# A gather ring of 8 rows, and the ninth row's 8 KB holding one block of the query weights

## The chip, the cores and the metric

The kernel runs on one core of a Trainium2 chip, as one program. The time is device microseconds (us) from the start of the program to its end, and the figure compared is the median of several executions. One execution was also recorded by the hardware profiler; all rows below come from that one.

## The reference

One decoder layer over 1024 tokens of width 1024, all in float32. First comes a mixer, which is retention and gated DeltaNet side by side between an input and an output projection. Then comes PEER: each token picks 128 experts out of 16384, and each expert contributes one scalar times a vector.

```
x = x + mixed @ w_out[l]                      # the mixer
h2 = _rmsnorm(x, ln2_w[l])
x = x + _peer(h2, peer_wq[l], peer_keys[l], peer_u[l], peer_v[l])
...
q = (xb @ wq).reshape(PEER_BLOCK, PEER_HEADS, 2, PEER_HALF)     # 8 heads x 2 halves
s = jnp.einsum('thpd,hpkd->thpk', q, sub_keys).astype(jnp.float32)
...                                            # top 16 of each half, then top 16 of their sums
act = jax.nn.gelu(jnp.einsum('tkd,td->tk', u_tab[ids], xb).astype(jnp.float32), approximate=False)
return jnp.einsum('tk,tkd->td', (gate * act).astype(xb.dtype), v_tab[ids])
```

## The kernel before

The tokens are worked on in eight chunks of 128, n = 0 to 7. Each engine runs its own instruction stream, written out in program order. In every stream two kinds of work are interleaved: the mixer and the routing of coming chunks, and the PEER steps of the present one.

**PEER steps.** A chunk has 64 steps (`PAIRS`), so the program has 512. One step needs two gathers. A gather is one indirect DMA that GpSimd (POOL) issues at L420. It brings 128 rows of u and v, 8 KB each and 1 MB together, into one row `uv[i % RING]` of a ring. The number of the gather is i, and step s owns gathers 2s and 2s+1. VectorE (DVE) forms the 128 dot products with u at L1022. ScalarE (ACT) makes gelu at L746 and the diagonal matrices at L752. TensorE (PE) multiplies these with v into `y_ps` at L445, one step later in its own program order, and raises `v_used`. That gives both rows of the step back. POOL waits for it before it may issue gather i:

```
if i >= RING:
    pool.wait_ge(v_used, (i - RING) // 2 + 1)
else:
    pool.wait_ge(*consumed(LAST_EARLY[i]))
```

**Weights.** The weights are 26 blocks of 1 MB: 14 of the input projection, 4 of the output projection, 8 of the PEER query. The query blocks are used in four pairs, here called q0 to q3; "the last block" is the second half of q3. SyncE (SP) loads the blocks in order at L387. Chunk 0 takes all 26, and the ring is empty then, so they go round eleven places: the two buffers `wbuf` and the nine ring rows. From chunk 1 on only the two `wbuf` take turns, and a load waits until PE has used the block before it in that buffer. Input blocks are loaded for chunks 0, 1, 2, 4 and 6; chunks 2, 4 and 6 (`"first"`) project the next chunk (`"second"`) along with their own. So after the last block of chunks 1, 3 and 5 SP goes on to input blocks, and after that of chunks 2, 4 and 6 to the output blocks of the next chunk, behind a wait for a stored result. PE uses the blocks at L494 and L502 (and L524 for a part of chunk 0). The last block of a chunk is used while PE's stream already alternates with PEER steps; behind it come the scores of the sub-keys (L537) and a copy of the activations (L702).

**In chunk 0** a gather into ring row i also waits until the last weight block that lay in that row is used (`LAST_EARLY`).

Of the kernel before, what the change touches and what calls it, by code (L numbers as in the profile page):

```python
# [22 lines left out]
KT = D // P  # L23
SEQ = 1024
NCH = SEQ // P
# [3 lines left out]
WB = 256  # L29
IN_BLOCKS, OUT_BLOCKS, Q_BLOCKS = 14, 4, 8  # L30
BLOCKS = IN_BLOCKS + OUT_BLOCKS + Q_BLOCKS
# [2 lines left out]
PAIRS = SLOTS // 2  # L34
STEPS = NCH * PAIRS
LAG = 1
RING = 9
DIAGS = 6
DOTS = 16
LEVELS = 7  # L40
# [4 lines left out]
KIND = ["start", "alone"] + ["first", "second"] * ((NCH - 2) // 2)  # L45

GROUPS = [[(0, 2), (2, 4), (4, PH)] if n == 0 else [(0, 4), (4, PH)] for n in range(NCH)]

EARLY = ["w0", "w1"] + [f"uv{i}" for i in (7, 8, 0, 1, 2, 3, 4, 5, 6)]
BUFFER = [EARLY[k % len(EARLY)] for k in range(BLOCKS)]  # L50


IN_NAMES = ("gk", "gq", "gv", "rqk", "rv", "rg", "gz")
# [62 lines left out]
def last_fills():  # L116


    places = []
    for n, kind in enumerate(KIND):  # L120
        if kind == "start":
            places += [None if name in LATE_NAMES else PLACE[n, name] for name in IN_NAMES]
        elif kind != "second":
            places += [PLACE[n, name + "+" * (kind == "first")] for name in IN_NAMES]
        places += [PLACE[n, name] for name in ("out0", "out1", "q0", "q1", "q2", "q3")]
    return places


LAST_FILL = last_fills()
BUFFER += [f"w{k % 2}" for k in range(BLOCKS, 2 * len(LAST_FILL))]  # L130


def earlier(k):

    return max((i for i in range(k) if BUFFER[i] == BUFFER[k]), default=None)


def loads_of(buffer, k):

    return sum(b == buffer for b in BUFFER[0:k + 1])  # L140


LAST_EARLY = {i: max((k for k, b in enumerate(BUFFER) if b == f"uv{i}"), default=None) for i in range(RING)}

# [59 lines left out]
def build(nc, x, w, w_ab, keysT, uv_tab, cols, rows, head_rows, tables, rope, qdec, small, out):  # L204
    with ExitStack() as ctx:
        def sb(name, shape, dt=F32):
            return ctx.enter_context(nc.sbuf_tensor(name, [P, *shape], dt))

        def sem(name):
            return ctx.enter_context(nc.semaphore(name))  # L210
# [20 lines left out]


        wbuf = [sb(f"wbuf{i}", [KT, WB]) for i in range(2)]
        acc = [sb(f"acc{i}", [D]) for i in range(2)]
        rowbuf = sb("rowbuf", [D])
        actT = sb("actT", [KT, P])
# [48 lines left out]

        uv = [sb(f"uv{i}", [2, D]) for i in range(RING)]
        h2 = [sb(f"h2_{i}", [2, D]) for i in range(2)]
# [26 lines left out]
        const_in, x_loaded, y_stored = sem("const_in"), sem("x_loaded"), sem("y_stored")  # L314
        start_up = sem("start_up")
        w_loaded = [sem(f"w_loaded{i}") for i in range(2)]
        w_free = sem("w_free")
        early_loaded = [sem(f"early_loaded{i}") for i in range(RING)]
        uv_loaded = [sem(f"uv_loaded{i}") for i in range(RING)]

# [5 lines left out]
        def event(name, n, i=0):  # L326

            return S[name], n * per_chunk[name] + i + 1
# [23 lines left out]
        def consumed(k):  # L352

            if k % 2 == 0:
                return w_free, k // 2 + 1
            if LAST_FILL[k // 2] is None:
                return late_made, k // 2 - 2
            return full, LAST_FILL[k // 2] + 1

        def weight_home(k):  # L360

            i = int(BUFFER[k][-1])
            if BUFFER[k][0] == "w":
                return wbuf[i][:, :, :], w_loaded[i]
            return uv[i][:, :, :].rearrange("p z (k c) -> p (z k) c", c=WB), early_loaded[i]
# [4 lines left out]
        @block.sync  # L370
        def _(sp):
            sp.dma_start(rowbuf[:, :], x[0]).then_inc(x_loaded, 16)
            for dst, src in ((tab[:, :, :], tables), (lnT[:, :, :], cols[:, 0:2 * KT].rearrange("p (z k) -> p z k", z=2)),
                             (w_ab_sb[:, :, :], w_ab), (headsb[:, :], head_rows.partition_broadcast(P)),
                             (conv_w[:, :, :], cols[:, 2 * KT:].rearrange("p (c j) -> p c j", j=4))):
                sp.dma_start(dst, src).then_inc(const_in, 16)

            loads = [0]

            def weights(blocks):  # L380
                for b in blocks:
                    k = loads[0]
                    loads[0] += 1
                    if earlier(k) is not None:
                        sp.wait_ge(*consumed(earlier(k)))
                    into, loaded = weight_home(k)
                    sp.dma_start(into, w[b]).then_inc(loaded, 16)  # L387

            for n in range(NCH):
                c = Chunk(n)  # L390
                if c.kind == "first":
                    sp.dma_start(x_ahead, x[n + 1]).then_inc(ahead_loaded, 16)
                if c.kind != "second":
                    weights(range(IN_BLOCKS))
                if n >= 2:
                    sp.wait_ge(y_stored, 16 * (n - 1))
                sp.dma_start(acc[n % 2][:, :], x[n]).then_inc(x2_loaded, 16)
                weights(range(IN_BLOCKS, BLOCKS))
                if n + 1 < NCH and KIND[n + 1] != "second":
                    sp.wait_ge(*event("h2T", n, 1))  # L400
                    sp.dma_start(rowbuf[:, :], x[n + 1]).then_inc(x_loaded, 16)
# [3 lines left out]
        def _(pool):  # L405
# [4 lines left out]
            for step in range(STEPS):  # L410
# [3 lines left out]
                for j in range(2):  # L414
                    i = 2 * step + j
# [3 lines that stand above are left out]
# [8 lines left out]
        def _(pe):  # L427
# [44 lines left out]
            def weight_block():  # L472
                k = blk[0]
                blk[0] += 1
                at_, loaded = weight_home(k)
                pe.wait_ge(loaded, 16 * loads_of(BUFFER[k], k))
                return at_
# [940 lines left out]
```

## Time and profile before

| what | value |
|---|---|
| median of 3 executions | 3224.86 us (3212.75, 3224.86, 3225.95) |
| the profiled execution | 3213.71 us, of which 3211.9 us are the span from the first to the last instruction |
| busy share of the span | PE 75%, DVE 64%, ACT 37%, POOL 35% |
| moved by DMA | 1266.29 MB, mean 394 GB/s |
| gathers | 1024 of 1 MB, 81.4% of the time of the 16 DMA engines |
| weight loads | 166 of 1 MB (146 into `wbuf`, 20 into ring rows) |

No engine is busy all the time, and the DMA engines nearly are. A busy share is a mean over stages with different limits, so it says where to look first and not what a change is worth.

### The profile page before, as it was taken

What the parts mean: (1) busy time and instruction counts of PE and PEld (TensorE: products, weight loads), DVE (VectorE), ACT (ScalarE), POOL (GpSimd) and SP (SyncE); (2) the same over time, 40 slices, a digit from 0 to 9 for tenths busy, and PEclk for the clock granted to TensorE, in tenths of its full rate; (3) what the DMA queues carried; (4) which work ended last, traced back from release to release, by engine and by line L of the source; (5) the groups of instructions that cost most, each with busy time, mean ns of one, the idle gap of its engine ahead of it and who ended that gap; (6) DMA issues with size and microseconds to landing.
All of it is one profiled execution on the core that took longest, in us unless ns stands there. A gap on an engine that the chain in (4) does not pass through costs nothing.

```text
span 3211.9 us, 36177 instructions
## 1 busy us (share of the span) xinstructions
PE 2421.8 (75%) x12528; PEld 1407.8 (44%) x12528; DVE 2066.2 (64%) x5346; ACT 1176.7 (37%) x3387; POOL 1134.4 (35%) x1030
## 2 busy tenths in 40 slices
PE   7878678996885678997776677898778567765555
PEld 6764256762461245663453134674345124521111
DVE  4265764667658874667748884566856986486444
ACT  2132533344333532435332533335433343233222
POOL 0033332234324443334433343333433343344442
PEclk9888799998897899998988799998898688877777
DMA  8279989999999999999999999999999999999998
GB/s 332 72 303 414 402 307 400 368 419 420 385 402 414 421 413 417 407 421 421 421 403 399 421 421 409 420 418 421 421 411 389 421 421 413 421 397 422 422 421 337
DMA packets 176439, 1266.29 MB, mean 394 GB/s; under 512 B 20096, under 2 KB 20096, under 8 KB 23808
## 3 DMA queue, kind: packets, MB, share of 16 engines
q0 software_dynamic: 147456, 1073.81, 81.4%
q1 hardware_dynamic: 26928, 183.84, 14.0%
q10 hardware_dynamic: 1872, 6.33, 0.5%
q8 instruction: 99, 1.62, 0.2%
q14 instruction: 84, 0.69, 0.1%
HBM read 1259.71 MB, written 4.19 MB: 394 GB/s over the span
## 4 chain that ended last, share of the span: by engine, by line
PE 42%; DMA 30%; DVE 18%; ACT 8%; issue 2%; POOL 1%; ACTq 0%; POOLq 0%; DVEq 0%
DMA uv<-uv_tab,ids 23%; PE y_ps L445 14%; PE bank L502 12%; DVE uv L1022 9%; PE bank L494 8%; DMA wbuf<-w 6%; PE bank L509 2%; ACT diag L752 2%; PE y_ps L524 1%; PE bank L702 1%; DVE area L1279 1%; DVE area L1073 1%; ACT actT L780 1%; PE bank L537 1%; POOL uv L420 1%
## 5 line engine op out<-in xcount | busy, mean ns | idle before, releaser
L420 POOL DMA_INDIRECT uv<-uv_tab,ids x1024 | 1133.9, 1107 | 2047.7 <-PE y_ps L445 1689.3
L1022 DVE CUSTOM_DVE_ANT_0 uv<-uv,h 128x1024 f32<-128x1024 f32 x1024 | 1231.5, 1223 | 723.2 <-DMA uv<-uv_tab,ids 718.3
L445 PE MATMUL y_ps<-uv,diag 128*64 128x512 f32 x4096 | 1203.1, 720 | 549.9 <-ACT diag L752 527.5
L445 PEld LDWEIGHTS y_ps<-uv,diag 128*64 128x64 f32 x4096 | 291.3, 157 | 1225.7 <-ACT diag L752 750.2
L746 ACT ACTIVATE gelu<-dots 128x2 f32<-128x2 f32 x512 | 103.5, 202 | 1279.0 <-DVE dots L1022 1278.3
L502 PE MATMUL bank<-actT,wbuf 128*128 128x128 f32 x2688 | 352.8, 295 | 61.4 <-DMA wbuf<-w 46.6
L502 PEld LDWEIGHTS bank<-actT,wbuf 128*128 128x128 f32 x2688 | 339.2, 209 | 113.6 <-issue 65.3
L752 ACT ACTIVATE diag<-gated,gelu 128x64 f32<-128x64 f32 x1024 | 300.7, 340 | 59.0 <-ACT gelu L746 0.8
L742 ACT ACTIVATE gated<-smalls,gate 128x64 f32<-128x64 f32 x1024 | 293.7, 335 | 7.8 <-DVE acc L1036 7.8
L494 PE MATMUL bank<-wbuf,actT 128*128 128x256 f32 x960 | 227.6, 391 | 19.9 <-DMA wbuf<-w 17.1
L494 PEld LDWEIGHTS bank<-wbuf,actT 128*128 128x128 f32 x960 | 181.7, 194 | 89.8 <-issue 41.3
L509 PEld LDWEIGHTS bank<-arena 128*128 128x128 f32 x1216 | 150.4, 198 | 96.7 <-issue 56.4
L509 PE MATMUL bank<-arena 128*128 128x128 f32 x1216 | 168.8, 290 | 23.6 <-DVE arena L1211 12.3
L1275 DVE MAX8 area<-arena 128x8 f32<-128x128 f32 (+1 forms) x384 | 78.6, 272 | 77.6 <-ACT arena L774 76.4
L746 ACT ACT_TABLE_LOAD x93 | 119.3, 1283 | 1.6
L774 ACT ACTIVATE arena<-bank 128x512 f32<-128x512 f32 x64 | 38.0, 595 | 199.9 <-PE bank L502 169.5
L1279 DVE FIND_INDEX8 area<-area,arena 128x8 uint32<-128x128 f32 (+1 forms) x384 | 99.6, 279 | 0.0
L494 PE MATMUL bank<-wbuf,actT_ahead 128*128 128x256 f32 x384 | 88.9, 384 | 0.0
L1073 DVE SCALAR_TENSOR_TENSOR area<-conv_in,conv_w,area 128x128 f32<-128x128 f32 x288 | 82.1, 347 | 2.5
L1022 DVE DVE_READ_ACCUMULATOR2_ANT dots<- 128x1 f32 x1024 | 83.4, 81 | 0.0
L494 PEld LDWEIGHTS bank<-wbuf,actT_ahead 128*128 128x128 f32 x384 | 71.3, 190 | 25.1 <-issue 16.2
L774 ACT ACTIVATE conv_in<-bank 128x512 f32<-128x512 f32 x24 | 14.4, 598 | 184.0 <-PE bank L502 184.0
(212 smaller groups left out, 1918.9 us busy)
## 6 DMA issues: line engine op xcount, KB each, us to landing
wbuf<-w SPq DMA_DIRECT2D x146, 1024.0 KB, 9.5
uv<-w SPq DMA_DIRECT2D x20, 1024.0 KB, 18.4
uv<-uv_tab,ids POOLq DMA_INDIRECT x1024, 13.9
acc<-x SPq DMA_DIRECT2D x8, 512.0 KB, 12.4
y<-acc ACTq DMA_DIRECT2D x8, 512.0 KB, 7.9
rowbuf<-x SPq DMA_DIRECT2D x5, 512.0 KB, 11.4
actT_ahead<-x SPq DMA_DIRECT2D x3, 512.0 KB, 15.7
keys_sb<-keysT ACTq DMA_DIRECT2D x1, 1024.0 KB, 17.0
```

What stands on the lines that cost most here:

```text
L420: nc.gpsimd.indirect_dma_start(out=uv[i % RING][:, :, :].rearrange("p z d -> p (z d)"), out_offset=None, in_=uv_tab, in_offset=bass.Indire ...
L445: done = mm(y_ps[z][64 * j:64 * j + 64, :], diag[:, i % DIAGS, :], uv[i % RING][:, 1, 512 * z:512 * z + 512], start=(s % PAIRS == 0), stop ...
L494: last = mm(b[:, WB * half_:WB * half_ + WB], src[:, k, :], wb[:, k, :], start=(k == 0), stop=(k == KT - 1))
L502: last = mm(b[:, o:o + P], wb[:, k, P * i:P * i + P], src[:, k, :], start=(k == 0), stop=(k == KT - 1))
L509: last = mm(b[:, P * h:P * h + P], lhs[:, h, :], rhs[:, h, :], start=True, stop=True)
L742: made = A(gated[:, step % 2, j, :], stack, ACT.Copy, scale=gate[n % 2][:, j, pair:pair + 1])
L746: A(gelu[:, step % 2, :], dots[:, d0:d0 + 2], ACT.Gelu).then_inc(S["gelu"], 1)
L752: made = A(diag[:, (2 * step + j) % DIAGS, :], gated[:, step % 2, j, :], ACT.Copy, scale=gelu[:, step % 2, j:j + 1])
L1022: V.tensor_tensor_reduce(out=u, in0=u, in1=h2[n % 2][:, j, :], scale=1.0, scalar=0.0, op0=ALU.mult, op1=ALU.add, accum_out=dots[:, i % DOT ...
L1073: last = V.scalar_tensor_tensor(dst, src, conv_w[:, i, j:j + 1], dst, ALU.mult, ALU.add)
L1275: last = V.max(vals(t)[:, o:o + 8], src(t))
L1279: last = V.max_index(index(t)[:, o:o + 8], vals(t)[:, o:o + 8], src(t))
```

## The change

The ring has eight rows in place of nine. The 8 KB per partition of the ninth become a tensor `kept`. The last block of the query weights is loaded into it once, in chunk 0, and SP skips its load in chunks 1 to 7. The other blocks of chunk 0 go round ten places in place of eleven, and from chunk 1 on the two `wbuf` take turns over 25 blocks (11 for a "second" chunk) in place of 26 (12).

```
-RING = 9
+RING = 8
...
-EARLY = ["w0", "w1"] + [f"uv{i}" for i in (7, 8, 0, 1, 2, 3, 4, 5, 6)]
-BUFFER = [EARLY[k % len(EARLY)] for k in range(BLOCKS)]
+EARLY = ["w0", "w1"] + [f"uv{i}" for i in (6, 7, 0, 1, 2, 3, 4, 5)]
+BUFFER = [EARLY[k % len(EARLY)] for k in range(BLOCKS - 1)] + ["kept"]
...
-BUFFER += [f"w{k % 2}" for k in range(BLOCKS, 2 * len(LAST_FILL))]
+for n in range(1, NCH):
+    moved = BLOCKS - 1 - IN_BLOCKS * (KIND[n] == "second")
+    loaded = sum(b != "kept" for b in BUFFER)
+    BUFFER += [f"w{(loaded + i) % 2}" for i in range(moved)] + ["kept"]
...
-    return sum(b == buffer for b in BUFFER[0:k + 1])
+    return 1 if buffer == "kept" else sum(b == buffer for b in BUFFER[0:k + 1])
...
+        kept = sb("kept", [KT, WB])
...
-        w_free = sem("w_free")
+        w_free, kept_loaded = sem("w_free"), sem("kept_loaded")
...
+            if BUFFER[k] == "kept":
+                return kept[:, :, :], kept_loaded
...
+                    if BUFFER[k] == "kept" and k >= BLOCKS:
+                        continue
```

On POOL's queue the first gathers stand like this before (uv0 to uv8 are ring rows; `routed` says that the first experts are chosen, `w_free` and `bank_full` that a first or second half of a weight pair is used):

```order
L408 CAST iota_f<-ids0 128x16 [waits start_up]
L420 DMA uv0<-uv_tab,ids0 128x2048 [waits bank_full,routed]
L420 DMA uv1<-uv_tab,ids0 128x2048 [waits w_free]
...
L420 DMA uv7<-uv_tab,ids0 128x2048 [waits w_free]
L420 DMA uv8<-uv_tab,ids0 128x2048 [waits bank_full]
L420 DMA uv0<-uv_tab,ids0 128x2048 [waits v_used]
L420 DMA uv1<-uv_tab,ids0 128x2048 [waits v_used]
```

And with the change:

```order
L416 CAST iota_f<-ids0 128x16 [waits start_up]
L428 DMA uv0<-uv_tab,ids0 128x2048 [waits w_free,routed]
L428 DMA uv1<-uv_tab,ids0 128x2048 [waits bank_full]
...
L428 DMA uv7<-uv_tab,ids0 128x2048 [waits bank_full]
L428 DMA uv0<-uv_tab,ids0 128x2048 [waits v_used]
L428 DMA uv1<-uv_tab,ids0 128x2048 [waits v_used]
```

Eight gathers, not nine, stand ahead of the first that waits for PE. The very first now waits for `w_free` and not for `bank_full`: ring row 0 last held block 24, the first half of q3 (by `EARLY`), where it had held block 15 of the output projection.

On SP's queue this is the end of chunk 0's loads and the begin of chunk 1's before (`late_made` and `h2T` are events of chunk 0's mixer):

```order
L387 DMA wbuf0<-w 128x2048 [waits late_made]
L387 DMA wbuf1<-w 128x2048 [waits w_free]
L387 DMA uv7<-w 128x2048 [waits late_made]
L387 DMA uv8<-w 128x2048 [waits w_free]
L401 DMA rowbuf<-x 128x1024 [waits h2T]
L387 DMA wbuf0<-w 128x2048 [waits w_free]
L387 DMA wbuf1<-w 128x2048 [waits bank_full]
```

And with the change:

```order
L395 DMA uv6<-w 128x2048 [waits w_free]
L395 DMA uv7<-w 128x2048 [waits late_made]
L395 DMA uv0<-w 128x2048 [waits w_free]
L395 DMA kept<-w 128x2048
L409 DMA rowbuf<-x 128x1024 [waits h2T]
L395 DMA wbuf1<-w 128x2048 [waits bank_full]
L395 DMA wbuf0<-w 128x2048 [waits w_free]
```

The kept block's load waits for nothing. Chunk 1's first two loads wait for the two halves of q1 (blocks 21 and 20), where they waited for those of q2 (blocks 22 and 23).

## Rows read from the trace of the kernel before

**Rows 1.** The page: DMA busy tenths and rate in 40 slices, then the gathers' queue.

```profile
DMA  8279989999999999999999999999999999999998
GB/s 332 72 303 414 402 307 400 368 419 420 385 402 414 421 413 417 407 421 421 421 403 399 421 421 409 420 418 421 421 411 389 421 421 413 421 397 422 422 421 337
...
q0 software_dynamic: 147456, 1073.81, 81.4%
```

**Rows 2.** Windows of 20 us; ends: clock, DMA share, GB/s.

```profile
160.00:180.00 20.00, 18.63 (x194) 17.95 (x194) 14.45 (x71) 5.96 (x10) 0.00 (x0) 1.00 0.01 1
...
220.00:240.00 20.00, 16.58 (x92) 13.94 (x93) 17.32 (x50) 5.68 (x19) 4.58 (x5) 0.74 1.01 408
...
2820.00:2840.00 20.00, 15.01 (x118) 7.66 (x118) 13.59 (x54) 10.05 (x33) 11.26 (x10) 0.92 0.90 338
...
3040.00:3060.00 20.00, 10.23 (x34) 2.34 (x32) 9.95 (x17) 5.07 (x20) 9.26 (x9) 0.80 1.02 422
```

**Rows 3.** Waits over the whole span: total, times, longest.

```profile
POOL uv L420 <- PE y_ps L445: 1689.3, 444, 14.3
...
DVE uv L1022 <- DMA uv<-uv_tab,ids: 718.3, 464, 8.3
```

**Rows 4.** The gathers and all that touches `uv`: time from issue to landing.

```profile
DMA to landing us min/median/max: 4.7/13.9/33.8
```

**Rows 5.** Chain that ended last: some gather pieces (start, length).

```profile
965.23 8.23 DMA uv<-uv_tab,ids
...
1719.25 8.27 DMA uv<-uv_tab,ids
...
2471.01 7.33 DMA uv<-uv_tab,ids
...
2828.49 7.83 DMA uv<-uv_tab,ids
...
2996.65 15.78 DMA uv<-uv_tab,ids
```

**Rows 6.** The same chain: pieces of weight loads, first, last, and last blocks.

```profile
252.40 9.55 DMA wbuf<-w
...
535.54 8.04 DMA wbuf<-w
...
1277.27 8.97 DMA wbuf<-w
...
2030.06 9.03 DMA wbuf<-w
...
2797.89 9.06 DMA wbuf<-w
```

**Rows 7.** PE at the last block of chunks 1, 3, 5 (idle time before it).

```profile
543.62 1.60 PE L502 MATMUL bank<-actT,wbuf 128*128 128x128 f32 x12 [2.48 <-DMA wbuf<-w]
...
1286.29 2.00 PE L502 MATMUL bank<-actT,wbuf 128*128 128x128 f32 x11 [2.01 <-DMA wbuf<-w]
...
2039.13 2.05 PE L502 MATMUL bank<-actT,wbuf 128*128 128x128 f32 x16 [2.55 <-DMA wbuf<-w]
```

**Rows 8.** PE at both halves of q3 of chunk 7.

```profile
2807.09 6.56 PE L502 MATMUL bank<-actT,wbuf 128*128 128x128 f32 x32 [3.59 <-DMA wbuf<-w]
...
2815.45 3.84 PE L502 MATMUL bank<-actT,wbuf 128*128 128x128 f32 x32
```

**Rows 9.** PE at the start: q1, both halves of q3, the first PEER step.

```profile
163.89 7.31 PE L502 MATMUL bank<-actT,uv 128*128 128x128 f32 x64
...
185.71 7.31 PE L502 MATMUL bank<-actT,uv 128*128 128x128 f32 x64
...
198.31 5.30 PE L445 MATMUL y_ps<-uv,diag 128*64 128x512 f32 x16 [3.44 <-ACT diag L752]
```

**Rows 10.** POOL and DVE at the start: the first gather, the second dot product.

```profile
181.16 1.10 POOL L420 DMA_INDIRECT uv<-uv_tab,ids  x1 [179.92 <-DVE gate L1346]
...
194.40 1.23 DVE L1022 CUSTOM_DVE_ANT_0 uv<-uv,h 128x1024 f32<-128x1024 f32 x1 [3.10 <-DMA uv<-uv_tab,ids]
```

## The prediction

> **What bounds the kernel now.** I read the DMA line of the page first. Once the gathers run, the DMA engines are busy in nine tenths or more of nearly every slice, at up to 422 GB/s, and 81.4% of their time is gathers [rows 1]. In windows of 20 us this is sharper. In the last chunk, with nothing but PEER steps on the chip, a window shows a DMA share of 1.02 at 422 GB/s [rows 2]; I call that full, and at 421 GB/s a transfer of 1.049 MB costs 2.49 us. Of the 149 such windows between 200 and 3180 us, 40 stand at 415 GB/s or less, the first at 220 us, the last at 2820 us with 338 GB/s [rows 2]. Side by side they make 17 stretches; in those the DMA queues ran dry.
>
> The waits tell why. POOL waits 1689.3 us for PE's PEER products, in 444 waits: nearly every gather goes out when a ring row comes back, so the ring decides how many are on their way. DVE waits 718.3 us for gathers to land [rows 3]. A gather takes 4.7 us from issue to landing at best and 13.9 us in the median [rows 4]; the 9.2 us between are other transfers ahead of it.
>
> The chain of waits shows where a gather sets the end. In the PEER-only part it passes through gathers of some 15 us [rows 5], so there the full DMA queue is the bound. Around each chunk's projections it leaves the gathers: it runs over PE and 22 loads of weights of some 9 us, from 252.40 to 2797.89 [rows 6]. It comes back in four short gathers of 7.33 to 8.27 us, at 965, 1719, 2471 and 2828 us [rows 5]. These follow the last query block of chunks 2, 4, 6 and 7, where no input blocks follow; rows come free there while the DMA has little to do.
>
> **The change, part by part.**
>
> *Seven loads of 1 MB fall away.* SP's queue loses the last block of chunks 1 to 7. If the DMA were the bound throughout, this would give 7 × 2.49 = 17.4 us. I go by the places. In chunks 1, 3 and 5 this very load is on the chain (535.54, 1277.27, 2030.06) [rows 6], and PE waits for it 2.48, 2.01 and 2.55 us [rows 7]; together 7.0 us. In chunk 7 PE waits 3.59 us for the first half of q3, which is still loaded, and not at all for the second [rows 8]; I take chunks 2, 4 and 6 to be like it. The load saved there lies just before the dry stretch: the DMA only falls idle earlier. So I take −7.0 us, with bounds of 0 (PE's waits turn into others) and −17.4.
>
> *One row fewer on its way.* By POOL's wait, gather i needed `v_used` at (i−9)//2+1 and now needs (i−8)//2+1. For an odd i = 2s+1 both say that step s−4 is done. For an even i = 2s it was step s−5 and is now s−4. So the step that is returned used to send out 2s+1 and, ahead of time, 2s+2; now it sends 2s and 2s+1. Step s needs both, and its second gather now stands behind its first. With a full DMA queue that costs nothing, since the bytes are the same and the queue is one gather shorter. With an empty one step s is ready 2.49 us later. Behind POOL's wait stand only further gathers; who waits for them is DVE, then ACT, then PE, which frees the next row. The four short pieces of the chain cost 4 × 2.49 = 10.0 us. In the other 13 dry stretches the same 2.49 us would be 32.4 us, but there the chain runs over PE, DVE and weight loads, and a late gather counts only where their slack is used up; I choose two fifths of it, 13 us. The term is +23 us. Its bounds: 0, if two transfers ahead are always there, and 40 × 2.49 = +99.6, if every dry window has its own row-limited exit.
>
> *The start.* The first gather went out at 181.16, when the first experts were chosen [rows 10]. It now waits for the first half of q3 as well, which PE ends at about 185.71 + 7.31/2 = 189.4 [rows 9]: 8.2 us later, and all gathers behind it. The second landed in time for its dot product at 194.40 [rows 10], 1.23 us long; PE's first step came at 198.31, held by ACT [rows 9], some 2 us after it needed to. So the step moves by some 6 us. Against this, chunk 1's first two loads may start when q1 ends, at 171.2 [rows 9], and not after q2's halves; the DMA share is 0.01 then [rows 2], so 2 × 2.49 = 5.0 us of work moves into idle time. How much of that is given back I cannot read; I take +4 us, bounds 0 and +8.2.
>
> *At nothing:* the kept block's own load replaces one into a ring row in the start, waits for nothing, and PE needs it only at 189 us; by the same row of the DMA the queues are idle then. Should that cover fail, it would cost one transfer, 2.49 us.
>
> *Sum:* 3213.7 (the profiled execution: 3211.9 of span and 1.8 around it) − 7.0 + 23 + 4 = 3233.7 us. That execution lies 11 us under the median of the runs shown, 3224.86. By the one base the result is 3234, by the other 3245. I say **3240 us**. A difference under 0.5%, some 16 us, could hardly be told from no change.
>
> **Rule and row.** By the shortest row a gather needs 4.7 us in all and 2.49 us of it is transfer [rows 4, 2], so two on their way would keep the DMA full, and the 9.2 us above that in the median are 3.7 transfers more. The Trainium skill says the same in DMA: Bandwidth & Descriptors, section Anatomy of one DMA — SWDGE (gpsimd) path: about 2.0 us fixed plus bytes over 436 GB/s, which makes 4.4 us for a gather, an estimate by that page. By that rule eight rows are plenty, the ring's term is 0 and the change is a gain; the first rival is this. The trace agrees with the fixed part, not with the rest: the page counts transfers, and a ring row is also held while DVE, ACT and PE work on it, which is how 40 windows ran dry with nine.
>
> **The rivals.**
> - *The ring is deep enough (faster).* The place is every dry stretch: if the rows there are short because PE is late, and PE had slack left for the gathers, one row fewer costs nothing, all seven loads count, and the start's delay is paid by the early loads. 3213.7 − 17.4 = 3196 us. For it: 109 of 149 windows full. Against: the four short gathers on the chain. It decides where the ring's term is under some 2 us. Chance 0.13.
> - *Weights land sooner (no change).* Gathers and weights share the engines, so with a shorter gather queue a weight load lands earlier. If each of the 22 loads on the chain gets half a transfer, 1.2 us, back, that is 26 us: 3234 − 26 = 3208 us, 3219 on the other base. For it: 9 us a load, where a gather alone takes 4.7. Against: one gather fewer matters to a load only when few are queued. Chance 0.27.
> - *Every dry window pays (much slower).* 3213.7 − 7.0 + 99.6 + 4 = 3310 us. For it: DVE's 464 waits for gathers are spread over all chunks. Against: in the middle of the projections PE, not the gather, is on the chain. Chance 0.15.
> - That the change doesn't do what it says is out: SP's queue shows the seven loads missing and POOL's shows eight gathers ahead of the first wait.
>
> **How the numbers follow.** The likeliest case, a little slower, has 0.45 and a range of its own of 3222 to 3262 (term of the ring 10 to 40, both bases); about 0.10 of it lies within 0.5%. The first rival's 0.13 are 0.08 faster and 0.05 within the bound, since 17.4 us is barely 0.5%. The second's 0.27 are within. The third's 0.15 are slower. So faster 0.08, the same 0.42, slower 0.50. The range of 3206 to 3295 leaves out the lower half of the first rival and most of the third.
>
> **What would show it.** Right: SP's loads down from 166 to 159 and bytes read by 7.3 MB; a median landing near 11.4 us, one transfer less; no wait of PE at the last block of chunks 1, 3 and 5; the first gather near 189.4 us; the chain's short gathers at the four ends 2.5 us longer; windows at the 17 stretches lower than before, those in the last chunk still at 421 GB/s. Wrong: DVE's wait for gathers unchanged and dry stretches no deeper (the first rival); weight loads clearly under 9 us on the chain (the second); windows of the last chunk or of the routing under 415 GB/s, which were full (the third, or worse).

## The result and the profile after

The changed kernel takes **3264.06 us** (median of 4 runs, 3249.96 to 3265.59), the kernel before 3223.32 us beside it (4 runs): a ratio of 1.0123, 95% interval 1.0087 to 1.0159. It is slower by some 40 us. Forecast were 3240 us and slower with a chance of 0.50; the range, 3206 to 3295, holds the time. The sign was right, and so was the path by which a lost row costs time where the DMA has run dry. But the sum gave +20 us (−7, +23 and +4), half of what came; it was the width of the range that held the time. The ring's term was too small, since the prediction put the stretches with a full DMA queue at nothing.

The profiled execution took 3263.84 us, close to its median, and that of before 3213.71 us, close to the lowest of its own. Some 10 of the 50 us between the two traces are therefore scatter.

The page of the changed kernel answers to [rows 1]:

```profile
span 3262.0 us, 36170 instructions
...
DMA  8279989899999999999999999999999999989998
GB/s 314 84 281 416 385 315 404 354 416 405 384 370 405 411 406 414 396 418 406 421 406 373 408 422 408 400 412 421 407 407 375 410 411 403 422 359 406 421 422 341
...
q0 software_dynamic: 147456, 1073.81, 80.7%
q1 hardware_dynamic: 25920, 176.50, 13.3%
...
HBM read 1252.37 MB, written 4.19 MB: 385 GB/s over the span
```

The gathers are the same 147456 packets. Fewer bytes move (the loads' queue carried 183.84 MB before), and they take longer. The tenths of the DMA line hardly show that; the line of GB/s does, with six slices at 420 or more, where [rows 1] has sixteen.

The waits, total, times and longest, answer to [rows 3]:

```profile
POOL uv L428 <- PE y_ps L453: 1727.8, 458, 14.3
...
DVE uv L1030 <- DMA uv<-uv_tab,ids: 799.8, 508, 14.4
...
POOL uv L428 <- PE bank L510: 189.4, 1, 189.4
...
PE bank L510 <- DMA wbuf<-w: 38.1, 20, 4.8
```

DVE waits 81.5 us longer for gathers and 44 times more. POOL waits 38.5 us longer for rows. The third row is the new wait of the first gather, for a half of q3. The last row is what the change bought. Before, it was this:

```profile
PE bank L502 <- DMA wbuf<-w: 46.6, 25, 4.7
```

What the missing bandwidth amounts to can be read from windows of 20 us, as in the prediction: those between 200 us and the last 20 us of the span that stand at 415 GB/s or less, and of each the transfer time that it lacks, (421 − x) / 421 × 20 us. Before, 40 of 149 windows lacked 83.7 us in all. After, 57 of 152 lack 145.2 us. That is 61.5 us more idle DMA; the seven saved loads are 17.4 us less work; the difference, 44 us, is most of the 50 between the traces.

Where it is new can be seen in the last routing. Two windows of the kernel before, in which chunk 7's experts are chosen (columns as in [rows 2]: window, then PE, PEld, DVE, ACT and POOL busy, clock, DMA share, GB/s):

```profile
2900.00:2920.00 20.00, 12.78 (x38) 3.16 (x36) 19.45 (x36) 8.46 (x28) 9.12 (x7) 0.70 1.02 423
2920.00:2940.00 20.00, 10.18 (x38) 2.59 (x36) 9.64 (x17) 5.81 (x24) 11.67 (x12) 0.89 1.01 421
```

The same stage in the changed kernel, some 45 us later:

```profile
2940.00:2960.00 20.00, 10.56 (x32) 2.31 (x28) 19.41 (x47) 8.49 (x21) 9.61 (x8) 0.74 0.98 380
2960.00:2980.00 20.00, 9.77 (x34) 2.40 (x32) 12.34 (x21) 5.27 (x21) 10.93 (x10) 0.84 0.99 396
2980.00:3000.00 20.00, 10.94 (x32) 2.50 (x32) 9.87 (x16) 5.17 (x21) 8.60 (x9) 0.82 1.01 422
```

DVE is busy 19.4 of 20 us in the first row of each fence, with dot products and the choice of the best experts by turns. Rows are held longer there, since each waits for DVE: in the kernel before, from the landing of a gather to the end of its step on PE it is 12.3 us in the median for gathers that land from 2880 to 2900 us, 10.3 for the next 20 us, and 5.9 from 2960 us on, where PEER steps are alone. In this execution with nine rows the DMA stayed full through the stage; with eight it falls to 380 GB/s. Once routing is over it is full again at 422.

The chain of waits of the changed kernel shows that dip, and behind it the part with PEER steps alone:

```profile
2953.37 3.49 PE y_ps L453 x8
2956.86 0.74 issue
2957.61 0.95 POOL uv L428
2958.55 0.30 issue
2958.86 0.93 POOL uv L428
2959.79 0.61 issue
2960.40 1.77 POOL uv L428
2962.16 0.30 issue
2962.47 10.99 DMA uv<-uv_tab,ids
...
3125.74 12.52 DMA uv<-uv_tab,ids
```

PE gives rows back, POOL sends three gathers one behind the other, and the chain waits for the third. The last row is a gather in the PEER-only part: 12.52 us, where [rows 5] has 15.78. The queue there is a transfer or so (2.49 us) shorter and still full, at no cost.

### The profile page after: what moved, and what is told of

It is laid out like the page before. It is cut to its first block, busy times and chain, and to the rows that moved or that the text cites. A ratio compares the mean times of both kernels' runs of the same rounds, so it can differ in the third digit from the quotient of the medians.

```text
span 3262.0 us, 36170 instructions
## 1 busy us (share of the span) xinstructions
PE 2430.5 (75%) x12528; PEld 1405.2 (43%) x12528; DVE 2069.2 (63%) x5346; ACT 1176.4 (36%) x3387; POOL 1140.0 (35%) x1030
## 3 DMA queue, kind: packets, MB, share of 16 engines
q0 software_dynamic: 147456, 1073.81, 80.7%
## 4 chain that ended last, share of the span: by engine, by line
PE 40%; DMA 30%; DVE 16%; ACT 7%; issue 4%; POOL 3%; ACTq 0%; POOLq 0%; DVEq 0%
DMA uv<-uv_tab,ids 25%; PE y_ps L453 14%; PE bank L510 11%; DVE uv L1030 8%; PE bank L502 7%; DMA wbuf<-w 5%; POOL uv L428 3%; PE bank L517 2%; ACT diag L760 2%; PE y_ps L532 1%; DVE area L1081 1%; ACT actT L788 1%; PE bank L545 1%; PE bank L710 1%; ACT gelu L754 1%
## 5 line engine op out<-in xcount | busy, mean ns | idle before, releaser
L510 PE MATMUL bank<-actT,wbuf 128*128 128x128 f32 x2464 | 324.0, 295 | 51.2 <-DMA wbuf<-w 38.1
L510 PEld LDWEIGHTS bank<-actT,wbuf 128*128 128x128 f32 x2464 | 311.9, 209 | 99.7 <-issue 58.8
L517 PE MATMUL bank<-arena 128*128 128x128 f32 x1216 | 164.5, 285 | 24.1 <-DVE arena L1219 12.3
L1287 DVE FIND_INDEX8 area<-area,arena 128x8 uint32<-128x128 f32 (+1 forms) x384 | 99.6, 279 | 0.0
L477 PE MATMUL bank<-tab,rowbuf 128*128 128x128 f32 x168 | 32.5, 356 | 57.5 <-ACT rowbuf L935 38.6
```

The lines of the kernel that those rows point to most:

```text
L510: last = mm(b[:, o:o + P], wb[:, k, P * i:P * i + P], src[:, k, :], start=(k == 0), stop=(k == KT - 1))
L517: last = mm(b[:, P * h:P * h + P], lhs[:, h, :], rhs[:, h, :], start=True, stop=True)
L1287: last = V.max_index(index(t)[:, o:o + 8], vals(t)[:, o:o + 8], src(t))
```

## The experiments

The prediction's theory: one row fewer makes the gathers late at the exits of the dry stretches, and the kept block gives some of it back. The rivals: the rows never count and the start does the harm; only the step from an odd to an even number of rows counts (the prediction's own argument on POOL's waits, taken alone); the kept block is worth nothing. The ratios are to the kernel before on the same chip, over five rounds; the times in microseconds below are the ratio's distance from 1 times 3220.

**Eight rows alone, all loads made.** The kernel before with:

```diff
-RING = 9
+RING = 8
...
-EARLY = ["w0", "w1"] + [f"uv{i}" for i in (7, 8, 0, 1, 2, 3, 4, 5, 6)]
+EARLY = ["w0", "w1"] + [f"uv{i}" for i in (4, 5, 6, 7, 0, 1, 2, 3)]
```

> Ring of 8, no kept block (its 8 KB lie idle): all 166 loads are made, and the late weight blocks of chunk 0 lie in ring rows 4 to 7, so that the first gather waits for the first experts alone, as with nine rows. Theory A (a row on its way is worth a transfer at each way out of a dry stretch; the kept block is worth only PE's waits, 3 to 7 us): the ring's term alone, about +46 us on the kernel before, ratio 1.014. Theory B (the kept block gives its whole transfer time, 17.4 us, and the row costs that much more): +58 us, ratio 1.018. Theory C (the loss of the changed kernel is its start and the new order of loads, not the row): under +10 us, ratio 1.003.

> The ring of 8 with all loads once more, beside the same with the kept block, on one chip: the kept block's worth at eight rows, which the two runs with half of the chunks left unclear. If it is the whole transfer time, as at nine rows: this one 17 us over the other. If PE's waits at three blocks: 7 us. If it is lost at eight rows: none. The ring's term itself should repeat, ratio 1.011.

Measured: 3256.94 us, ratio 1.0109 (1.0088 to 1.0130), and again 3254.92 us, 1.0116 (1.0098 to 1.0133). The ring's term is +35 to +37 us, not +23; it is also less than the 46 and 58 that were expected of this run. Its windows lack 132.2 and 137.0 us, 48 to 53 more than before. Besides the row one thing differs: with fewer early places the last blocks of chunk 0 come round differently, and chunk 1's first loads go out at 167.47 us (180.49 before). That is earlier, so it doesn't explain the loss. The routing windows are dry in it too, without a kept block and with the early start:

```profile
2900.00:2920.00 20.00, 8.91 (x30) 1.95 (x28) 19.83 (x85) 4.99 (x20) 8.98 (x8) 0.84 1.02 422
2920.00:2940.00 20.00, 11.30 (x32) 2.57 (x28) 15.90 (x57) 8.00 (x21) 8.13 (x7) 0.70 0.99 399
2940.00:2960.00 20.00, 9.98 (x26) 2.23 (x28) 19.65 (x35) 7.89 (x23) 9.77 (x7) 0.73 0.98 385
```

**Eight rows and the kept block, the start mended.** The changed kernel with the early blocks in another order, so that the first gathers need no row of q3:

```diff
-EARLY = ["w0", "w1"] + [f"uv{i}" for i in (6, 7, 0, 1, 2, 3, 4, 5)]
+EARLY = ["w0", "w1"] + [f"uv{i}" for i in (5, 6, 7, 0, 1, 2, 3, 4)]
```

> The changed kernel with one edit: the late weight blocks of chunk 0 lie in ring rows 5 to 7, so the first gather no longer waits for the first half of q3. Theory A (the lag of the first PEER step, 4.4 us, is carried to the end): 4 us less than the changed kernel, ratio to the kernel before 1.011. Rival (a start delay is made good in the first dry stretch): no difference, 1.0123. Beside the ring of 8 with all loads the difference is the kept block alone: 3 to 7 us by A, 17 us by theory B.

> The other of the pair: ring of 8, kept block in all chunks, start mended. Ratio 1.0074 if the first comparison holds; 1.011, no better than with all loads, if the kept block is worth nothing at eight rows.

Measured: 3244.56 us, 1.0074 (1.0058 to 1.0090), and again 3248.36 us, 1.0103 (1.0086 to 1.0121). The two intervals barely touch. Against eight rows alone the kept block gives 0.35% and 0.13%, 11 and 4 us, 8 in the mean (12 and 7 us by the medians).

**The changed kernel once more**, beside other runs of before:

> The changed kernel itself once more, on the chip and beside the runs of the others: the start's term is the difference to the ring of 8 with the start mended (1.0074). If the start costs the 4 us by which the first step is late: ratio 1.0087. If the first comparison holds: 1.012, a start term of 16 us.

Measured: 3254.95 us, 1.0119 (1.0099 to 1.0139). The late start thus costs 0.16 to 0.49% at eight rows, 5 to 16 us, by differences whose own uncertainty is some 0.3%.

**Nine rows and the kept block; ten rows.** Neither fits into the memory. Both make room by leaving out the sub-keys: rows of a constant table take their place in the products with the queries (as many products), so other experts are chosen and the sub-keys' load of 1 MB falls away.

```diff
-        keys_sb = sb("keys_sb", [16, P])
+        key_rows = [tab[:, i, :] for i in (0, 1, 11, 12, 13, 14)]
...
```

with `RING = 9` in the changed kernel (and the order of before for the start), and with `RING = 10` and `EARLY` over rows 0 to 9 in the kernel before.

> Ring of 9 and the kept block together. Its 8 KB are those of the sub-keys, which are replaced by six of the constant tables (so other experts are picked, and the 1 MB of sub-keys is not loaded at the start): the same work otherwise. It shows the kept block alone at nine rows. Theory A: PE's waits at three last blocks, 3 to 7 us: 3216 to 3220 us, ratio 0.998. Theory B: 17.4 us, 3206 us, ratio 0.9946.

> Ring of 10, no kept block, all loads; the tenth row takes the 8 KB of the sub-keys, which are replaced by six of the constant tables (other experts are picked, 1 MB less is loaded at the start). Theory A: a row more takes a transfer from the ways out of dry stretches that are left, less than the ninth row was worth: -25 us, ratio 0.992, and fewer windows at or under 415 GB/s than 40. Parity theory (with an even number of rows both gathers of a step wait for the same earlier step, and that alone is what costs): no better than nine, ratio 1.00 or above.

Measured: nine and the kept block 3204.92 us, 0.9951 (0.9933 to 0.9968); ten rows 3206.26 us, 0.9954 (0.9938 to 0.9969). A tenth row still gives 15 us (20 against the control below); its windows lack 72.6 us. With nine rows the kept block is worth 16 us (21 against the control), about all of the seven transfers' 17.4.

**The control of those two**, the kernel before with the sub-keys left out in that way:

> The kernel before with the sub-keys replaced by six of the constant tables (other experts are picked, 1 MB less is loaded at the start), nine rows, all loads: the base of the two earlier runs with nine and ten rows that used the sub-keys' 8 KB. If that replacement is neutral, as both theories need: 3221 us, ratio 1.000. If other experts or the missing load account for the gain of those two runs: ratio 0.995.

Measured: 3224.10 us, 1.0016 (1.0000 to 1.0031). The replacement gains nothing, so both gains are the edits' own (0.62 and 0.65% against the control).

**Seven rows and the kept block.** The changed kernel with `RING = 7` and `EARLY` over rows 2, 3, 4, 5, 6, 0, 1:

> Ring of 7, kept block, start mended. Theory A (each row less deepens the dry stretches and makes new ones): the step from eight to seven costs more than the 36 us from nine to eight, say 50 us: 3295 us, ratio 1.023, with windows at or under 415 GB/s on more places than the mix stages. Parity theory (an even number of rows is what costs): no slower than eight rows, ratio 1.007.

Measured: 3323.95 us, 1.0339 (1.0321 to 1.0358): 76 to 85 us above eight rows with the kept block, where 50 were expected. An odd number of rows is no help, and ten rows were a gain on nine, so the parity rival falls. Of its windows 89 of 154 lack 215.1 us. Four windows of the last routing with seven rows:

```profile
2960.00:2980.00 20.00, 10.08 (x28) 2.46 (x30) 19.80 (x83) 5.07 (x20) 6.96 (x8) 0.72 0.97 374
2980.00:3000.00 20.00, 10.90 (x30) 2.44 (x26) 14.38 (x51) 7.81 (x20) 6.59 (x6) 0.68 0.89 374
3000.00:3020.00 20.00, 9.19 (x26) 2.02 (x24) 19.51 (x37) 7.14 (x21) 9.23 (x8) 0.74 0.97 378
3020.00:3040.00 20.00, 10.79 (x32) 2.68 (x32) 9.22 (x16) 5.50 (x23) 6.90 (x8) 0.76 1.00 402
```

and with ten:

```profile
2880.00:2900.00 20.00, 11.39 (x32) 2.60 (x30) 17.03 (x36) 9.66 (x20) 8.64 (x7) 0.71 1.01 422
2900.00:2920.00 20.00, 11.18 (x40) 2.62 (x40) 14.66 (x32) 6.34 (x25) 11.04 (x12) 0.91 1.02 422
```

Ten rows hold this stage full, eight lose two windows of it, seven all four of these. Nine are at the edge: they hold it in the kernel before and in the control, but in the execution with the kept block and in that with the late start (below) one window dips, here in that order:

```profile
2920.00:2940.00 20.00, 12.20 (x40) 2.70 (x36) 10.01 (x17) 5.07 (x20) 9.99 (x11) 0.83 1.00 411
...
2920.00:2940.00 20.00, 12.79 (x46) 2.79 (x42) 13.18 (x22) 6.33 (x25) 10.90 (x10) 0.86 0.99 404
```

The price of a row rises steeply from eight rows to seven.

**The kept block in some chunks only.** The mended kernel, with the block kept in chunks 1, 3 and 5, or in 2, 4, 6 and 7, and loaded in the others:

```diff
-    moved = BLOCKS - 1 - IN_BLOCKS * (KIND[n] == "second")
+    keeps = n in (1, 3, 5)
+    moved = BLOCKS - keeps - IN_BLOCKS * (KIND[n] == "second")
...
-    BUFFER += [f"w{(loaded + i) % 2}" for i in range(moved)] + ["kept"]
+    BUFFER += [f"w{(loaded + i) % 2}" for i in range(moved)] + ["kept"] * keeps
```

> Ring of 8 with the start mended; the kept block is used in chunks 1, 3 and 5 alone, where PE waited for its load; in chunks 2, 4, 6 and 7 it is loaded as before. The step of the prediction (a load saved just before a dry stretch gives nothing): all of the kept block's worth at eight rows is here, so the time is that with all chunks kept, ratio 1.007. The rival (each transfer saved gives its time wherever it lies): 3 of 7 parts of about 12 us, so some 7 us over it, ratio 1.0095.

> The other half: the kept block is used in chunks 2, 4, 6 and 7 alone, ahead of the dry stretches, and loaded as before in chunks 1, 3 and 5. The step of the prediction: nothing, so the time is that of eight rows with all loads, ratio 1.011. The rival: 4 of 7 parts of about 12 us, 7 us less, ratio 1.0088.

Measured: 3251.74 us, 1.0114 (1.0089 to 1.0139), and 3259.09 us, 1.0135 (1.0113 to 1.0157). Neither half is a gain on eight rows alone, and together they were one. The pair is inconclusive: the effects, some 4 to 11 us, are no larger than what separates two runs of one kernel here.

**The late start alone.** The kernel before with nine rows and all loads, its first gather sent back behind q3:

```diff
-EARLY = ["w0", "w1"] + [f"uv{i}" for i in (7, 8, 0, 1, 2, 3, 4, 5, 6)]
+EARLY = ["w0", "w1"] + [f"uv{i}" for i in (0, 8, 1, 2, 3, 4, 5, 6, 7)]
```

> The kernel before with one edit: ring row 0 holds the first half of q3 in chunk 0, as in the changed kernel, so that the first gather waits for it; nine rows, all loads. The start's term alone. The prediction's value: +4 us, ratio 1.001. If the whole delay of the first gather stays: 8 us, 1.0025. If the difference of the changed kernel to the mended one is the start: 14 us, 1.0044.

Measured: 3219.86 us, 1.0006 (0.9991 to 1.0020). The start does not explain 40 us; alone it costs between −3 and +6. Chunk 1's first loads are not early in this run (180.72 us), so it has the delay without what the prediction set against it.

## Why the prediction was right, and where its sum was not

**The four exits: right.** The prediction gave 2.49 us to each. The chain's pieces show it badly: they are 7.91, 8.68, 9.15 and 9.38 us in the changed kernel, where [rows 5] has 8.23, 8.27, 7.33 and 7.83, since a piece's begin moves too. The steps show it. Before, at the first of the four, PE does the step at 963.06 and then three more in one go (24 products, eight a step):

```profile
963.06 1.89 PE L445 MATMUL y_ps<-uv,diag 128*64 128x512 f32 x8
965.19 5.37 PE L445 MATMUL y_ps<-uv,diag 128*64 128x512 f32 x24 [0.25 <-ACT diag L752]
```

After, it does two and has to wait for the third:

```profile
977.11 1.89 PE L453 MATMUL y_ps<-uv,diag 128*64 128x512 f32 x8
979.74 3.65 PE L453 MATMUL y_ps<-uv,diag 128*64 128x512 f32 x16 [0.75 <-ACT diag L760]
985.70 2.45 PE L453 MATMUL y_ps<-uv,diag 128*64 128x512 f32 x8 [2.31 <-ACT diag L760]
```

From the first step to the fourth it was 5.6 us (the third step of the group of 24 starts at 968.68) and is 8.6: 3.0 us. The other three exits give 2.4, 4.0 and 2.9 by the same two starts, 12.3 in all for 10.0 foretold. With all loads and eight rows they are 3.1, 2.2, 2.9 and 2.8. With ten rows none exceeds 0.4.

**The rest of the ring: the mis-sized term.** "I choose two fifths of it, 13 us", over the 13 other dry stretches, and "With a full DMA queue that costs nothing". The whole ring is 35 to 37 us (both runs with eight rows alone), so the rest is 24 to 27. Where it arises can be worked out from the starts of the 512 PEER steps, eight rows alone against before: a step's delay is the difference of its two starts, and what a stretch costs is the growth of the delay over it. Over the whole program the delay grows by 46 and 49 us in the two profiled executions. Some 10 and 14 of these are scatter: the profiled execution of before lies 7 and 6 us under the medians beside the two, and they lie 2 and 8 over their own.

How much falls to the 17 stretches that were dry hangs on where one lets them end. Up to the end of their windows it is 11 and 14 us, the four exits included; with the 20 us behind each it is 26 and 27 (control with nine rows: −1 and −4). So whether two fifths was near stays open. The second sentence failed by either count. In the six longest runs of full windows of before (980 to 1180, 1360 to 1600, 1740 to 1940, 2140 to 2360, 2480 to 2700, 2840 to 3180 us) the delay grows by 13.1 and 16.5 us, and in each of the six by something. Executions with nine rows show 0.4 (the control), 3.9 (the late start) and −1.6 (the kept block) there, that with ten rows 1.8. Each of these stretches holds the end of a chunk's routing. Windows that read full were not all safe: the two of the last routing shown above lack 3.1 us by themselves, (421 − 380) / 421 × 20 and (421 − 396) / 421 × 20.

For the last routing the profile of before has a sign of it. The time from issue to landing, min, median and max, in its window from 2900 us, which runs at 423 GB/s:

```profile
DMA to landing us min/median/max: 7.8/8.6/9.8
```

and in the window from 3000 us, at 420 GB/s:

```profile
DMA to landing us min/median/max: 14.3/15.2/16.7
```

The shortest gather takes 5.4 us. The 4.7 of [rows 4], which the prediction took for it, is a load of weights into a ring row; the issues of the gathers alone (L420) have:

```profile
DMA to landing us min/median/max: 5.4/13.9/25.2
```

So the 9.2 us that the prediction put ahead of the median gather are 8.5. The window from 3000 us has 9.8 us of other transfers ahead of its median gather, that from 2900 us 3.2, little more than one transfer, while its rows are held about twice as long. That a row fewer takes one transfer off, and unevenness does the rest, is argued. Nor does the time to landing name all the places. Of the 109 full windows 13 stand at a median of 11.5 us or less. Over their own 20 us these 13 show 5 and 8 of the 35 us by which the delay grows in all full windows, 0.4 and 0.6 us each, against 0.3 in the others; read 10 us later, since a step follows its gathers, 0.6 against 0.2. Most of the cost lies in windows that this sign does not mark, and what makes those thin stays open.

**The loads: size right, places not shown.** SP issues 139 loads into its two buffers and 19 early ones into ring rows (146 and 20 before), with one into the kept block 159 of 166, as foretold. PE runs the last block of chunks 1 and 5 without a wait:

```profile
547.88 3.74 PE L510 MATMUL bank<-actT,kept 128*128 128x128 f32 x32
...
2061.19 5.44 PE L510 MATMUL bank<-actT,wbuf 128*128 128x128 f32 x32 [2.42 <-DMA wbuf<-w]
2066.46 3.74 PE L510 MATMUL bank<-actT,kept 128*128 128x128 f32 x32
```

and so it does in chunk 3. But in chunk 5 the block ahead of it now waits 2.42 us, about as long as the last one did [rows 7]: a wait of that size stands one block earlier. Over the last four blocks of the three chunks PE waits 4.6 us where it waited 12.5, so most of the waits went and did not move. At eight rows the kept block gives 4 to 11 us for the 7.0 foretold. The reason given for 7.0 was that four of the seven loads lie before dry stretches and give nothing; with nine rows all seven are worth 16 us, so that reason doesn't hold there. Why a saved load is worth less with eight rows, if it is, stays open: the two halves did not settle it, and 4 to 11 us are read from differences with an uncertainty of some 0.3%.

**The start: right.** The first gather is sent as foretold, at 189.4 plus the issue:

```profile
190.62 1.11 POOL L428 DMA_INDIRECT uv<-uv_tab,ids  x1 [189.38 <-PE bank L510]
```

and PE's first step, at 198.31 before [rows 9], comes 4.4 us later:

```profile
202.68 3.68 PE L453 MATMUL y_ps<-uv,diag 128*64 128x512 f32 x8 [7.57 <-ACT diag L760]
```

SP's next loads go out early, as foretold (180.49 us before):

```profile
171.47 0.82 SPq L395 DMA_DIRECT2D wbuf<-w  x2
```

Alone at nine rows the delay is worth 2 us or so; the +4 fits. At eight rows it may be more (5 to 16 us), which no interval here settles. The measured terms make 36 − 8 + 2 = +30 us, against +38 and +40 for the changed kernel; the 8 to 10 us left over would be a start that costs more with eight rows, or scatter.

**The rivals.** "The ring is deep enough" falls with eight rows alone: the term is 35 us, not 0. The rule that the prediction set beside it, from the Trainium skill, DMA: Bandwidth & Descriptors, section Anatomy of one DMA — SWDGE (gpsimd) path, made a gather 4.4 us, an estimate by that page. The trace has 5.4 for the shortest, one us more, so the agreement that the prediction saw rested on the weight load of 4.7. By 5.4 us three on their way would do; even a tenth row gives 15 us, since a row is also held after the landing. "Weights land sooner" is not needed: PE's waits for weights are 45.5 us with eight rows alone and 46.6 before. Nor did it happen: the weight loads on the chain are 9.4 us in the mean before and 9.5 in the changed kernel. "Every dry window pays" goes too far: 99.6 us for a ring that costs 36, though a second row lost would bring the sum past it (36 + 76 to 85). Its sign of a wrong forecast, dry windows in the routing that were full, did appear, in a small measure; I had tied it to that rival alone. The median landing of 11.4 us can't be read, since the trace of the changed kernel has no landings of gathers. An estimate is left: if the packets of the gathers' queue are put in the order of their ends, 144 a gather, and each gather is given the end of its 144th, the median is 11.9 us before and 10.2 after. That reading lies under the landing (13.9 before), so only the difference counts, 1.7 us for the 2.5 foretold.

**No faster kernel came of it.** Mended, eight rows are 1.0074 to 1.0103 of before: better than the change, worse than nine rows. The two that gain half a per cent need 8 KB that only leaving out the sub-keys gave.

## What to carry to other kernels

A slot of a transfer ring is taken up twice, while its transfer is on its way and while its users hold it. Before giving one away, read both times also where the DMA looks full, not only where it is dry. In the last routing a short time to landing (8.6 us for 15.2) and a long hold (12.3 and 10.3 us for 5.9) stood at the place that then ran dry. Elsewhere no sign read in the trace of before was enough, and the run with one row fewer gave the price. A ring's price is steep on one side: here the tenth row gave 15 to 20 us, the ninth 36 and the eighth 76 to 85, so the first row lost says little of the next. And where early data passes through the ring, which of it comes last into which slot decides when the ring can start.

## What the runs showed of the hardware

With PEER steps alone on the chip, the DMA moves 418 to 424 GB/s in windows from 3040 us on, whether ten, nine, eight or seven gathers are allowed; the rows only change how long each gather stands in the queue. Pieces of the chain there, first with ten rows, then, in the second fence, with seven:

```profile
3066.54 17.50 DMA uv<-uv_tab,ids
3091.38 17.52 DMA uv<-uv_tab,ids
```

```profile
3128.76 8.70 DMA uv<-uv_tab,ids
```

The shortest such pieces are 8.70 us with seven rows, 12.43 with eight, 13.66 with nine and 17.35 with ten: 8.7 us over three rows, 2.9 each. A piece's begin moves too, so the single steps are uneven. By the estimate from packet ends, the medians of the gathers sent from 3060 us on are 8.1, 10.3, 13.4 and 14.7 us, 2.2 a row. Both lie near one transfer, 2.49 us. I had taken a shorter queue for harmless wherever the rate was full; it is so in this part, where the work that holds a row never changes.
